# Four table-row buffers and four gather buffers in place of three and five

### What does this kernel compute?

```python
def peer_ffn(f, wq, k1, k2, u_tab, v_tab):
    ...
        top, pos = lax.top_k(cand, PEER_TOPK)
        idx = jnp.take_along_axis(cand_idx, pos, axis=-1)
        gate = jax.nn.softmax(top, axis=-1)
        act = jax.nn.gelu(jnp.einsum('thkd,td->thk', u_tab[idx], fb)) * gate
        return jnp.einsum('thk,thkd->td', act, v_tab[idx])
```

### What does the change do?

The ring of table pieces gets a fourth buffer, the 4 KB at place 116, and the ring of gathered rows loses it and has four. The dense table ring reaches place 116 at its fourth load, so that load waits until the routing of tile 0 has read its scores from there (`s_read`).

```diff
-SLOTS = 3
-ROWS_IN = 5
+SLOTS = 4
+ROWS_IN = 4
...
-        ring = [at(kb, D) for kb in (96, 100, 112)]
-        rows_in = [at(kb, D) for kb in (21, 25, 104, 108, 116)]
+        ring = [at(kb, D) for kb in (96, 100, 112, 116)]
+        rows_in = [at(kb, D) for kb in (21, 25, 104, 108)]
...
             for n in range(2 * NE1):
+                if n == SLOTS - 1:
+                    sp.wait_ge(sem("s_read"), 1)
                 if n >= SLOTS:
                     released(n - SLOTS)
                 ring_load(n)
```

### What did one profiled run look like?

The page is one execution under the profiler, slowest core; times in us unless marked ns, Lnnn a source line. Parts: engine busy times, 40 slices in busy tenths (PEclk is TensorE's granted clock), DMA queues, the critical chain, the costliest instruction groups (busy, mean ns, idle before and its releaser), DMA issues.

```text
span 2250.1 us, 24301 instructions
## 1 busy us (share of the span) xinstructions
PE 1955.0 (87%) x8740; PEld 1338.0 (59%) x8740; DVE 1438.6 (64%) x2795; ACT 528.5 (23%) x1147; POOL 627.8 (28%) x518
## 2 busy tenths in 40 slices
PE   5799899658888887898999995999999999988992
PEld 2367564127777777543588784999975555433440
DVE  1371744754445443146799999888877778756667
ACT  1300412331111112201110103554534444200000
POOL 0000000000000000000226555666655556644543
PEclk9898899879999999999999997999999999998996
DMA  9111103330000002501579897999999899999996
GB/s 387 38 58 38 47 19 116 113 118 1 1 1 1 1 1 78 194 10 38 175 270 385 324 399 268 368 379 372 368 360 342 321 354 363 360 400 395 408 400 227
DMA packets 126823, 478.02 MB, mean 212 GB/s; under 512 B 14304, under 2 KB 15200, under 8 KB 123632
## 3 DMA queue, kind: packets, MB, share of 16 engines
q0 software_dynamic: 73728, 268.47, 31.7%
q1 hardware_dynamic: 52976, 208.00, 24.5%
HBM read 470.10 MB, written 6.31 MB: 212 GB/s over the span
## 4 chain that ended last, share of the span: by engine, by line
PE 53%; DVE 24%; DMA 15%; issue 4%; ACT 3%; POOL 1%; SPq 1%; DVEq 0%; ACTq 0%; POOLq 0%
PE psum L359 53%; DMA arena<-in_peer_u,idxG 6%; DMA arena<-in_peer_v,idxG 6%; DVE arena L1879 3%; DVE arena L1893 3%; DVE arena L1435 1%; DVE arena L1646 1%; POOL arena L1307 1%; DMA arena<-in_pos 1%; DVE arena L1648 1%; ACT arena L984 1%; DVE arena L1618 1%; DVE arena L1622 1%; DVE arena L1811 1%; DVE arena L1808 1%
## 5 line engine op out<-in xcount | busy, mean ns | idle before, releaser
L359 PE MATMUL psum<-arena 128*128 128x128 f32 (+7 forms) x8522 | 1924.5, 390 | 230.3 <-DVEq L1329 74.4
L359 PEld LDWEIGHTS psum<-arena 128*128 128x128 f32 (+2 forms) x8522 | 1311.0, 195 | 837.1 <-issue 535.5
L1307 POOL DMA_INDIRECT arena<-in_peer_u,idxG x256 | 342.0, 1336 | 1441.2 <-DVEq L1329 1076.8
L1893 DVE SCALAR_TENSOR_TENSOR arena<-arena 128x1024 f32<-128x1024 f32 x254 | 324.9, 1279 | 69.6 <-DMA arena<-in_peer_v,idxG 63.3
L1879 DVE CUSTOM_DVE_ANT_0 arena<-arena 128x1024 f32<-128x1024 f32 x256 | 312.4, 1220 | 80.8 <-DMA arena<-in_peer_u,idxG 79.3
L1307 POOL DMA_INDIRECT arena<-in_peer_v,idxG x256 | 285.3, 1114 | 152.6 <-DVE arena L1879 90.1
L1233 ACT ACTIVATE arena<-iota,arena 128x128 f32<-128x128 f32 x512 | 163.2, 390 | 8.5 <-DVEq L1329 5.5
L1646 DVE COPY_PREDICATED arena<-levels,psum 128x512 f32<-128x512 uint8 x60 | 43.9, 731 | 124.1 <-PE psum L359 124.1
L1239 ACT ACTIVATE arena<-arena 128x512 f32<-128x512 f32 x128 | 91.4, 714 | 135.2 <-PE psum L359 135.2
L1845 DVE TENSOR_TENSOR arena<-arena,psum 128x256 f32<-128x256 f32 x128 | 53.4, 417 | 78.1 <-PE psum L359 78.1
L1161 ACT ACTIVATE arena<-psum 128x512 f32<-128x512 f32 x72 | 43.0, 597 | 216.3 <-PE psum L359 216.3
(11 more groups left out here) (211 smaller groups left out, 784.9 us busy)
## 6 DMA issues: line engine op xcount, KB each, us to landing
arena<-in_peer_ut SPq DMA_DIRECT2D x128, 512.0 KB, 6.6
arena<-in_peer_v SPq DMA_DIRECT2D x128, 512.0 KB, 6.8
arena<-in_ada_w SPq DMA_DIRECT2D x16, 1024.0 KB, 5.3
arena<-in_w_in SPq DMA_DIRECT2D x25, 512.0 KB, 3.5
arena<-in_ada_w SPq DMA_DIRECT2D x4, 2048.0 KB, 14.1
arena<-in_wqT SPq DMA_DIRECT2D x16, 512.0 KB, 4.2
h_scratch<-arena SPq DMA_DIRECT2D x8, 512.0 KB, 5.3
arena<-in_peer_u,idxG POOLq DMA_INDIRECT x256, 7.8
```

The source lines that it names most:

```text
L359: return pe.matmul(o, l, r, start=start, stop=stop, **k)
L1307: e.indirect_dma_start(rows_in[row % ROWS_IN], None, table, bass.IndirectOffsetOnAxis(ap=idxG[:, tile, c:c + 1], axis=0))\
L1893: stt(acc, x, w, acc, ALU.mult, ALU.add).then_inc(sem("row_used"), 1)
```

### How long did it take before?

| what | value |
|---|---|
| median of 3 runs | 2248.27 us |
| the profiled execution, its time and span | 2251.9 us, 2250.1 us |
| PE, DVE, ACT, POOL busy | 87%, 64%, 23%, 28% of the span |
| moved by DMA | 478.02 MB |
| gathers | 512 of 512 KB, first issued near 1078 us, last at 2220.8 us |
| table loads | 256 of 512 KB, the last issued at 2195.4 us |
| last matmul of the table stage | starts at 2205.2 us |

### What was predicted before the run?

The prediction took the gathers, on full DMA engines late in the kernel, to bound the end. Its terms of 5 to 10, 3 to 8 and 3 to 5 us summed to +11 to +23, taken as +20: 2268 us, range 2238 to 2318.

### Faster or slower?

New time over old: 1.0374, so slower.

The kernel takes 2333.28 us (median of 4 runs, 2322.25 to 2342.75) against 2248.53 us before (4 runs): a ratio of 1.0374, 95% interval 1.0326 to 1.0421. It is slower by 85 us. The profiled execution of after has a span of 2320.5 us, at the fast end of its runs, so the two traces differ by 70 us.

What follows compares the result with a forecast made beforehand.

Steps and rivals of the forecast that it cites:

- the gathers arrive last and set the end: Late in the kernel, on full DMA engines: the end follows the gathers, which arrive last, in VectorE's order.
- TensorE's waits for table pieces: From 1940 us, 51.8 us of weight-load waits: the fourth table buffer removes part, which alone gives the end nothing.
- The new wait at the fourth table load: At the fourth table load: the wait is over before the load is due and costs nothing.
- the way to the other side: Table pieces held up the shared order, shorter queue serves gathers too: some 15 us of waits vanish, 2233 us; no own chance.
- the landing would shorten by most of what the missing buffer asks: After 1940 us: fewer outstanding transfers shorten the queue, most but not all of the needed fall, leaving 3 to 8 us.
- a landing of 5.5 us: Landing needed, down from 7.3 us, so a buffer comes round every 8.2 us instead of 10.2 us.
- the shortest landing in the early stretch, 4.1 us: A landing of 4.1 us occurs, taken as a sign that most of the needed shortening would come.
- the stretch in which VectorE is full: From 1200 to 1300 us: a thinner cushion adds gather waits that delay the gate blocks, 5 to 10 us.
- the part after 1940 us: Last 280 us: gathers keep most of their pace with four buffers, losing 1% to 3%, 3 to 8 us.
- the gathers left alone: After the table stream ends sooner: four gathers alone fill the DMA engines worse, 3 to 5 us.

### Why was the prediction wrong?

The main cause of the measured 85 us is the loss of the fifth gather buffer. With four gather buffers and the table ring left at three the kernel took 2341.76 us, a ratio of 1.0392 (1.0351 to 1.0432). With four table buffers and the five gather buffers kept it took 2249.66 us, a ratio of 1.0003 (0.9985 to 1.0022). The change as a whole gave 1.0374 (1.0326 to 1.0421). If the fourth table buffer won anything back beside the lost one, it is too small to be seen between these intervals.

**Right in part: what bounds the end, and which way it moves.** The prediction said that the gathers arrive last and set the end, that TensorE's waits for table pieces are off the path, and that the kernel gets slower. TensorE's weight loads waited 51.8 us for table pieces before and 12.1 us with the fourth table buffer alone, and the time didn't move. TensorE's busy time, 1955.0 us before and 1957.4 us after, adds nothing either. The new wait at the fourth table load was said to cost nothing, and the kernel that had it and kept five gather buffers lost nothing. The same run answers the way to the other side, that the table pieces held up the shared order and the kernel would take 2233 us: with their waits gone it took 2249.66 us. That the gathers set the end holds for the last part: from 1950 to 2190 us their landing is 79.9% of the chain that ended last (followed back from the last instruction) before the change. From 1400 to 1700 us TensorE's matmuls are 96.3% of it, and from 1700 to 1900 us 90.2%.

**Wrong: the size of the loss, +20 us forecast and +85 us measured.** The step that failed was that the landing would shorten by most of what the missing buffer asks, so that only 1% to 3% would be left to pay. From 2000 to 2200 us the kernel before issues 96 gathers, one in 2.08 us, so its five buffers come round in 10.4 us (the time from one gather into a buffer to the next into the same). Four must come round in 8.3 us for the same pace. The kernel after issues 89, one in 2.25 us, and its four come round in 9.0 us. The round got shorter by 1.4 us, nearly all of it by the landing (8.4 to 7.1 us for `peer_u` between 1950 and 2190 us), where 2.1 us was needed. What was missing is 0.66 us, 8% of a round. Paid in each of the 512 / 4 = 128 rounds it would be 84 us, if every stretch were like this one. That it comes so near to the measured 85 us is in part luck: one gather more or less in the 89 moves it by 13 us, and in the two traces that it is read from the last gather is 71 us late.

The prediction asked for a landing of 5.5 us, from the 7.3 us of 1100 to 1400 us and the pace of 2000 to 2200 us. Near the end `peer_u` landed in 8.4 us, so about 6.3 us would have done there, and 7.1 us came. The prediction took the shortest landing in the early stretch, 4.1 us, as a sign that most of the way could be had. It was a rare value: with table loads of 64 KB in place of 512 KB, the landing of `peer_u` still had a median of 5.4 to 6.0 us between 1700 and 1900 us, and when the table loads of the changed kernel were over (2240 us on), its last `peer_v` gathers landed in 4.8 to 6.5 us, median 5.6. The landing that was needed lay little above what hardly any table traffic leaves, while the table loads went on.

The Trainium skill, "DMA: Bandwidth & Descriptors", section "Anatomy of one DMA — SWDGE (gpsimd) path", fits the time in us of one DMA that GpSimd issues as 2.0 plus its bytes divided by 436e3. By that an estimate for one gather of 512 KB alone is 3.2 us. The traces stay above it and don't test it: no gather of `peer_u` landed under 4.1 us before or after the change, and no run here had a single gather in flight all along.

**Wrong: where the loss falls.** The terms were 5 to 10 us for the stretch in which VectorE is full (about 1200 to 1300 us), 3 to 8 us for the part after 1940 us, and 3 to 5 us for the gathers left alone. The time from 1400 to 1940 us had no term. In the traces about 23 us are lost up to the 127th gather (1401 us before), 31 us from there to the 375th (1941 us), and 18 us after that. The largest part fell where the sum had nothing: TensorE was full there and set the pace, which left the gathers little slack, and with four buffers they took the pace over. From 1400 to 1700 us TensorE's matmuls went from 96.3% to 5.1% of the chain that ended last and the landing of gathers rose to 70.9%; TensorE was busy for 295.8 of 300 us before and 281.2 us after. A late row does more than make VectorE wait: VectorE's steps for TensorE's gate operands stand in the same program order, and TensorE waits for them, 24.2 us before and 51.3 us after between 1080 and 1660 us.

With table loads of 64 KB this part of the loss nearly vanished. The kernel with four gather buffers was 1.8 us behind that with five at the first `peer_v` table piece (up to 7 us, counted from its own first gather), and the matmuls stayed 99.2% of the chain from 1400 to 1700 us. It is the landing under competition that lets the gathers fall behind TensorE there. At the last gather it was 42.7 us behind, 34 us of them after the 375th gather, since at the end the gathers alone set the pace: 108 sets in 200 us with five buffers, 96 with four.

**The range**, 2238 to 2318 us, had room for the gathers to follow the number of buffers only a little. That holds upwards: a sixth buffer gave 19 us (2229.64 us, ratio 0.9911), as TensorE's matmuls stayed 96.7% of the chain from 1400 to 1700 us and the landing of `peer_u` rose to 10.1 us at the end. It doesn't hold downwards: the fifth was worth 93 us (2341.76 against 2248.82 us), five times as much. From 1400 to 1700 us the DMA share fell from 0.98 to 0.93 with four buffers of each kind, so the engines, full before, were no longer kept full.

What stays open is what the 5 to 6 us of a landing almost without table loads consist of (the issue on GpSimd, the other gathers in flight, or the fetch itself), and whether the fourth table buffer gives back a few microseconds where the gathers are slow. How the loss divides over the stretches is read from one trace of each kernel.

### What carries over to other kernels?

When a ring of buffers is made smaller, divide the round by hand: time between issues times the number of buffers before, the same pace times the new number after, and ask which part of the round can give the difference. Take the part's floor from the median in a stretch with little competition, not from its minimum, and multiply what is missing by the number of rounds. And a wait that is plain in the profile (here 52 us of TensorE's) is worth a buffer only if it lies on the chain that ends last. Read that chain stretch by stretch: where a full engine hides another stream, ask how much slack the stream has, since a smaller ring can put it on the chain there too.

### What did the runs show of the hardware?

- The landing of a gather of 128 rows of 4 KB depended on the traffic less than expected. It had a median of 5.4 to 6.0 us at 250 GB/s of traffic or so (table loads of 64 KB, 1700 to 1900 us), and 8.4 us at 400 GB/s with five gather buffers and full table loads.
- Taking out seven eighths of the table bytes, 117 of 478 MB moved, gave the kernel with five gather buffers only 46 us (2251.57 to 2205.27 us, 2.1%): TensorE is busy for 195 of 200 us from 1700 to 1900 us then, and its matmuls are 97.6% of the chain that ended last there.
- With the same small table loads the kernel with four gather buffers takes 2247.16 us, about as long as the kernel before with all its bytes and five. In this kernel one gather buffer (4 KB per partition) was worth as much as a quarter of the traffic.
